# Up units of a feed-forward as 512-column matmuls, with a convolution product on ScalarE

## The diff under test

Of the 88 up units, all but the first three now use `paired` in place of `std`: the high weights meet the high and the low activations in one 512-column matmul, which puts the two products in the two halves of a bank. ScalarE copies the first half to `rawu`, VectorE adds the second half to it and frees the bank. ScalarE then makes the convolution's first product with its bias, the other two stay with VectorE, and VectorE takes the addition ahead of the split of the next weights.

```diff
                 if i == 0:
                     tiled([("up", 0, k) for k in range(3)], 0)
-                    std(("up", 0, 3), 3)
+                    paired(("up", 0, 3), 3)
                 elif i < 11:
                     for k in range(4):
-                        std(("up", i, k), k)
+                        paired(("up", i, k), k)
                 if i < 11:
                     for k in range(4, 8):
-                        std(("up", i, k), k % 4)
+                        paired(("up", i, k), k % 4)
...
                         act.activation(rawu[k % 2][:, 2:T + 2], bank[k % 4][:, 0:T], ACT.Copy)\
-                            .then_inc(bank_free[k % 4], 1)
+                            .then_inc(half_taken if i or k > 2 else bank_free[k % 4], 1)
                     if k % 2 == 0 and (k or i):
                         finish()
+                    if i < 11:
+                        act.wait_ge(bank_free[k % 4], freed[UNIT["up", i, k]])
+                        o = sil[:, :] if k % 2 else cva[k // 2 % 2][:, :]
+                        c = 4 * i + k // 2 + 44 * (k % 2)
+                        act.activation(o, rawu[k % 2][:, 2:T + 2], ACT.Identity, scale=pr("conv", 3 * c + 2),
+                                       bias=pr("conv_b", c)).then_inc(conv_begun, 1)
...
             def conv(i, n):
-                raw_tile(n % 4)
                 u = rawu[n % 2]
...
-                seq(v.tensor_scalar(o, u[:, 2:T + 2], pr("conv", 3 * k + 2), pr("conv_b", k), ALU.mult, ALU.add))
+                v.wait_ge(conv_begun, B.up("conv_begun"))
...
                     if i < 11:
+                        if i or n > 2:
+                            added(rawu[n % 2][:, 2:T + 2], n % 4)
                         ahead("up", i, n)
+                        if not i and n < 3:
+                            raw_tile(n % 4)
```

More of the change, by code:

```diff
@@ L328, in program @@
         raw_free = sem("raw_free")
+        conv_begun = sem("conv_begun")
         mix_ready = sem("mix_ready")
```

## The program it belongs to

```python
def _conv_ffn(h, w_up, conv_w, conv_b, w_down):
    T = h.shape[1]
    u = h @ w_up
    up = jnp.pad(u, ((0, 0), (CONV_WIDTH - 1, 0), (0, 0)))
    y = conv_b
    for j in range(CONV_WIDTH):
        y = y + conv_w[j] * up[:, j:j + T]
    val, gate = jnp.split(y, 2, axis=-1)
    return (jax.nn.silu(gate) * val) @ w_down
```

## Baseline

| what | value |
|---|---|
| median of 3 runs | 2723.42 us (2720.49 to 2726.0) |
| the profiled execution | 2724.08 us, span 2722.3 us |
| TensorE, VectorE, ScalarE, GpSimd busy, whole span | 96%, 69%, 40%, 43% |
| the same between 1000 and 1400 us (feed-forward) | 400.00, 343.90, 164.66, 371.00 of 400 us |
| granted clock between 1000 and 1400 us | 1.00 |
| VectorE there, mean ns: weights' remainder (L1892) | 2748 |
| second product, value and gate (L2301) | 552 and 657 |
| third product, value and gate (L2302) | 485 and 524 |
| gating product (L2307), hidden remainder (L2312) | 988 and 1031 |

### One profiled run, no edit

The page is one execution under the profiler, slowest core; times in us unless marked ns, Lnnn a source line. Parts: engine busy times, 40 slices in busy tenths (PEclk is TensorE's granted clock), DMA queues, the critical chain, the costliest instruction groups (busy, mean ns, idle before and its releaser), DMA issues.

```text
span 2722.3 us, 46656 instructions
## 1 busy us (share of the span) xinstructions
PE 2603.0 (96%) x20272; PEld 2355.5 (87%) x20272; DVE 1870.2 (69%) x2270; ACT 1099.5 (40%) x1312; POOL 1165.9 (43%) x656
## 2 busy tenths in 40 slices
PE   5999989998999999999999999999999999999997
PEld 2678867788989999999999899899888888889986
DVE  2237853378978888888897876675546884886554
ACT  2243411244434444344346453443443443444443
POOL 0043762025899999999981575880000000000001
PEclk8889999899999999999999999999999999999998
DMA  8957676876877777777765786875757656666664
GB/s 308 341 170 198 174 277 222 287 195 180 247 231 241 237 237 239 240 246 239 239 213 138 204 220 191 216 221 149 191 190 185 164 173 177 179 164 169 189 184 118
DMA packets 745003, 570.49 MB, mean 210 GB/s; under 512 B 44608, under 2 KB 629440, under 8 KB 744672
## 3 DMA queue, kind: packets, MB, share of 16 engines
q1 hardware_dynamic: 744800, 567.52, 70.3%
HBM read 565.38 MB, written 2.10 MB: 208 GB/s over the span
## 4 chain that ended last, share of the span: by engine, by line
PE 81%; DVE 9%; POOL 4%; DMA 3%; ACT 2%; issue 1%; SPq 0%; DVEq 0%; POOLq 0%
PE bank L850 20%; PE bank L853 10%; PE bank L817 6%; PE bank L818 6%; PE bank L819 6%; PE bank L833 5%; PE bank L837 5%; PE bank L834 5%; DVE w_low L1892 3%; PE bank L806 2%; PE bank L1101 2%; PE bank L888 2%; PE bank L887 2%; PE bank L886 2%; POOL prod L657 2%; POOL acc L658 1%
## 5 line engine op out<-in xcount | busy, mean ns | idle before, releaser
L1892 DVE TENSOR_TENSOR w_low<-ring,w_high 128x2048 fp32r<-128x2048 f32 (+1 forms) x389 | 950.3, 2444 | 336.9 <-ACT w_high L1437 329.6
L1437 ACT ACTIVATE w_high<-ring 128x2048 fp32r<-128x2048 f32 (+1 forms) x389 | 738.0, 1900 | 353.9 <-DMA ring<-w_up 130.7
L850 PE MATMUL bank<-acts,w_high 128*128 128x512 f32 x2784 | 672.4, 394 | 4.8 <-DVE zs L2007 3.2
L850 PEld LDWEIGHTS bank<-acts,w_high 128*128 128x128 f32 x2784 | 514.0, 189 | 109.1 <-issue 7.6
L657 POOL TENSOR_SCALAR prod<-adf,cact 128x512 f32<-128x512 f32 x165 | 379.1, 2298 | 24.1 <-DMA adf<-w_ada 8.0
L853 PEld LDWEIGHTS bank<-acts,w_low 128*128 128x128 f32 x2784 | 356.9, 191 | 15.0 <-DVE w_low L1892 1.5
L833 PE MATMUL bank<-acts,w_high 128*128 128x256 f32 x1504 | 365.8, 284 | 0.0
L834 PE MATMUL bank<-acts,w_high 128*128 128x256 f32 x1504 | 364.9, 283 | 0.0
L853 PE MATMUL bank<-acts,w_low 128*128 128x256 f32 x2784 | 361.2, 283 | 1.1 <-DVE w_low L1892 1.1
L671 POOL TENSOR_TENSOR sumf<-sqf 128x256 f32<-128x256 f32 x1 | 0.7, 737 | 788.8 <-ACT sqf L1873 788.8
L658 POOL TENSOR_TENSOR acc<-prod,acc 128x512 f32<-128x512 f32 x165 | 292.9, 1775 | 13.8
(11 more groups left out here) (464 smaller groups left out, 4000.7 us busy)
## 6 DMA issues: line engine op xcount, KB each, us to landing
ring<-w_in SPq DMA_DIRECT2D x176, 1024.0 KB, 5.8
ring<-w_up SPq DMA_DIRECT2D x88, 1024.0 KB, 5.8
ada<-w_ada SPq DMA_DIRECT2D x76, 1024.0 KB, 6.4
adf<-w_ada SPq DMA_DIRECT2D x44, 1024.0 KB, 8.0
ring<-w_down SPq DMA_DIRECT2D x44, 1024.0 KB, 6.2
ring<-w_out SPq DMA_DIRECT2D x16, 1024.0 KB, 5.9
adg<-w_ada SPq DMA_DIRECT2D x64, 256.0 KB, 5.3
ring<-w_mla SPq DMA_DIRECT2D x16, 1024.0 KB, 5.5
```

The lines of the kernel that those rows point to most:

```text
L850: pe.matmul(o, wh[:, j], both, start=j == 0, stop=False, skip_group_check=True)
L1437: act.activation(WH[s][:, 0:WIDE[n]], ring[s][:, 0:WIDE[n]], ACT.Copy).then_inc(high_done, 1)
L1892: v.tensor_tensor(WL[s][:, 0:WIDE[n]], ring[s][:, 0:WIDE[n]], f32(WH[s][:, 0:WIDE[n]]), ALU.subtract)\
```

## Forecast, written ahead of the run

TensorE was taken to set the pace in the feed-forward: 2723.4 us less 16 us saved on up units plus 2 us of new TensorE waits gave 2709 us, range 2703 to 2723.

## Timing with the edit

The edit hardly moved the run time (+0.42%).

The changed kernel takes 2733.86 us (median of 12 runs), the kernel before 2721.89 us in the same sessions. The ratio is 1.0042, with a 95% interval of 1.0026 to 1.0058: some 7 to 16 us slower, where 14 us faster was forecast.

A forecast was written before the change was run, and what follows sets the result against it.

The forecast's parts named there:

- What TensorE saves: TensorE, up units: 5.57 us from start to start in place of 5.76, 0.19 us less, 16 us over 85 units.
- What the addition and the product cost VectorE: VectorE, each up unit: gives up the first product, 0.71 or 0.62 us, and takes an addition of 0.42 us.
- The length of VectorE's pair: VectorE, value and gate pair: 10.59 us of work, some 11.6 us with 0.5 us waiting a unit; TensorE's is 11.14.
- The lag is within the nearly two units by which the split runs ahead: VectorE in eight up units: falling behind 0.45 us a pair, 1.8 us in all, is covered by its head start.
- The four down units give it back: Down units of the feed-forward: VectorE has room there and recovers the 1.8 us lost over eight up units.
- The way to the other side that was named: VectorE's up units: hand-overs cost 0.9 us each, a pair 12.4 us, TensorE ends at about 2742 us; slower given 0.09.

## Looking back

### Why the prediction was wrong

**The main cause.** The time went into TensorE's waits for VectorE. TensorE's own work did become shorter, by 1.5 us a round of eight up and four down units: with three quarters of GpSimd's arithmetic left out, a round takes 68.49 us with the change and 70.01 us without, and the change is 10.5 us faster (2697.91 against 2708.44 us). In the full kernel VectorE could not follow: a round took 70.35 us, 1.9 us of it in TensorE's waits. VectorE takes 12.30 us for a pair of up units late in a round, against TensorE's 11.14, and the change took its head start away, because it waits for each unit's first half before it splits the weights of the unit two ahead. With those two steps of VectorE swapped and nothing else, the kernel went from 1.0042 to 0.9996 of the time before (2724.03 us). The swap gave back the head start and also shortened VectorE's pairs (the first three of a round took 33.9 to 34.5 us in place of 35.75); the share of each in the 12 us is not shown.

**What TensorE saves: right.** The prediction took 0.19 us a unit off TensorE from units that ran in the two forms before, and that was measured: starts are 5.57 us apart in place of 5.76. The Trainium skill, page "TensorE: Matmul & The Clock Gate", section "Back-to-back issue gap", gives an isolated matmul's gap as the column count over 2.4 plus 2.5 ns, and sets it apart from a stream of weight loads and matmuls, which this kernel is. An estimate by that formula has two 256-column matmuls exceed one of 512 by only 2.5 ns. In this case's stream 16 matmuls of 256 columns took 1.91 us and 16 of 512 took 3.65 us, that is 120 and 228 ns each: two of the one exceed one of the other by 12 ns, and the rows decide.

**What the addition and the product cost VectorE: right.** The addition took 0.42 us, as forecast, and moving the product away helped: with the product put back on VectorE the kernel took 2768.54 us, about 34 us more than with it on ScalarE (ratios 1.0168 and 1.0042 to the kernel before).

**The length of VectorE's pair: the step that failed.** The prediction took mean durations over 400 us, 10.59 us of work, allowed 0.5 us of waiting a unit, and came to 11.6 us a pair and a lag of 0.45 us a pair. Late in a round the pair is 12.30 us and the lag 1.16. The mis-sized term is the work and not the waiting: the pair from 1160.12 us had 11.3 us of work (5.86 for the splits where 5.50 was reckoned, 2.67 for the second and third products where 2.22 was) and 0.76 us of waiting where 1.0 was allowed. The means hid that the splits take longer late in a round (2.74 and 3.12 us) than at its start (2.29): the kernel before already needed 12.36 us for a pair there against TensorE's 11.52, which could be read from two starts of one line. The step that ran against GpSimd stretched most: with GpSimd's arithmetic cut the hidden remainder took 418 ns and not 1512. Nor is the stretch a property of VectorE alone: GpSimd's steps repeated with the same period as VectorE's pair, 12.29 us here and 13.29 us with the product put back on VectorE, where that pair took 13.28. The Trainium skill, page "SBUF — State Buffer", section "Who interferes with whom", says that a VectorE instruction with two inputs in SBUF contends with a GpSimd instruction that reads SBUF, and one with at most one does not, outside certain modes. The trace agrees: the addition, which reads one operand from PSUM, took 424 and 425 ns with and without the cut.

**"The lag is within the nearly two units by which the split runs ahead": failed.** That was the lead of the old order. In the new one VectorE stands 5.54 us at the start of every round for the first addition, with the split still to do; in the old one it split in that time. So the lag of the two later pairs, 2.3 us (the first is held to TensorE's pace), could reach TensorE at the first down unit (0.87 us of waiting there, and 1.9 us lost in a round by all waits), and a round went from 70.01 to 70.35 us where 68.45 was expected.

**"The four down units give it back": not in the last round.** The prediction let VectorE catch up in the four down units. In the last round TensorE waited 4.73 us in place of 1.42, and 1.9 us more went to a granted clock of 0.62 behind that wait. That stretch gives 5.0 us of the difference between the two profiled executions, the eight steady rounds 2.75.

**The way to the other side that was named** put it down to hand-overs of 0.9 us a unit, a pair of 12.4 us and an end at 2742 us. The late pair came out so, but not for that reason: the waiting in it was 0.76 us, and with GpSimd's work cut and all hand-overs kept, the pair was 11.13 us, TensorE's own pace.

**Why the swap did not give the forecast 2709 us.** With VectorE's two steps swapped, GpSimd, busy 95%, is late with its buffers; the load that waits for them holds back two down units' weights, which are issued behind it. Three of eight steady rounds lasted 69.8 to 73.9 us, and the first two rounds 123.2 us in place of 119.4. With the swap and three quarters of GpSimd's arithmetic left out together, all steady rounds are 68.5 us (2697.21 us). That GpSimd works through the late loads rather than through VectorE is read from the trace of the swap, and was not tried by itself.

### What to carry to other kernels

Before a bound engine is made faster, take the period of the engine that feeds it from two starts of one line in the slowest part of the cycle, not from means over the cycle. Where an engine works ahead, a new step that waits for the finished unit belongs behind the work that can be done early. Two engines that slow each other (here VectorE at 82% busy and GpSimd at 91%), with one order of issue for all loads, left no room here for a gain of 2% a round: with the order put right GpSimd was busy 95% and its loads held up the weights.

### What the runs showed of the hardware that was not expected

- A VectorE subtraction of 128 x 256 with both operands in SBUF took 418 ns with GpSimd mostly idle and 1512 ns beside GpSimd's multiplications and additions; an addition of the same size with one operand in PSUM took 424 to 425 ns in both.
- VectorE and GpSimd ran in step late in a round: a pair of up units on VectorE and three multiply and add pairs on GpSimd repeated together every 12.36 us before the change, every 12.3 us after it, and every 13.3 us with 1.4 us more work a pair on VectorE. With the split ahead of the addition that subtraction took 838 ns.
- A wait of TensorE of 3.85 us was followed by a granted clock of 0.69 over 5 us, one of 4.73 us by 0.62 over 5 us, and the time lost to it, 1.7 and 1.9 us (14 and 16 matmuls of 0.12 us fewer in those 5 us), was some 40% of the wait again.
